# Loading the next chunk's x at the first MLP piece instead of the sixth gates' piece

## The chip, the cores and the metric

The kernel runs on 8 cores of one Trainium2 chip. The batch of 16 sequences is split over the cores, two for each, and the cores share nothing: each runs the same program on its own data. The metric is the device time of the slowest core in microseconds.

## The reference, cut to what matters

One layer of a decoder with two token mixers side by side and an MLP behind them, for x of 16 x 4096 x 1024 in float32:

```python
h = rmsnorm(x, g_mix);  z = h @ w_in                     # 1024 -> 512 + 256 + 128 + 64 + 1024 + 1024
a  = pool_mixer(u_pool, ...)                             # causal means over 2/4/8/16 rows, then 512 -> 1024
bm = mla_mixer(c_q, c_kv, k_rope, cos, sin, ...)         # 8 heads, low-rank q and kv, causal softmax, -> 1024
x = x + (sigmoid(gate_a) * a + sigmoid(gate_b) * bm) @ w_out
x = x + square(relu(rmsnorm(x, g_mlp) @ w_mlp_in)) @ w_mlp_out     # 1024 -> 4096 -> 1024
out = rmsnorm(x, g_final)
```

Matmuls take bf16 operands and sum in fp32.

## The kernel before, in words

**Chunks.** A core's two sequences are cut into 16 chunks of 512 tokens (`N = 16`, `nch = 8` for each sequence). Everything is kept transposed: channels on the 128 partitions, tokens along the free axis. Work of neighbouring chunks is staggered. Iteration i computes, in this order on TensorE: the input projection of chunk i (`z`, 8 tiles), the mixer outputs of chunk i-1 (`mix`), the queries of chunk i, the output projection of chunk i-1 (`wo`, 8 tiles), the gates of chunk i (`g`, 16 tiles, function `gate_tile`, line 504), and then the attention of chunk i with the MLP of chunk i-1 woven in (`mlp_group`: 32 groups of `w1` at line 520, 32 of `w2` at line 535). "Chunk i" below means iteration i.

**Weights.** They do not fit in SBUF. They come in pieces of 128 x 2048 (512 KB in bf16), in a fixed order, the list `RING`: z0 to z3, mix0 to mix5, wo0 to wo3, g0 to g7, w1-0 to w1-15, w2-0 to w2-15. Each goes into one of `NSLOT = 5` slots of `ring` in turn, so piece n can only be issued when TensorE has released piece n-5. One gates' piece serves two tiles of 8 matmuls, and so does a `w1` piece.

**Two queues.** In the first chunks a piece is loaded from the fp32 weights by GpSimd's queue with a cast to bf16 (`by_cast`, line 1329). In one chosen chunk, given by `kept_in`, SP writes the cast piece back to a bf16 copy in HBM (`keep`, line 1388); from the chunk after that, SP loads it from there (line 1381). `kept_in` is 2 for z, 3 for wo, 5 for even and 6 for odd gates' pieces, 2 to 5 for w1 and w2 by the piece's number modulo 4. So in chunks 1 to 4 all gates' pieces are casts, in chunk 5 all are casts and the even ones are also written back, in chunk 6 the odd ones are casts that are written back and the even ones plain loads, and from chunk 7 on every piece is a plain load on SP's queue. A write-back of piece n stands in SP's program behind the issue of piece n+2 and waits for piece n to have landed.

**x.** The activations of two chunks live in `xb[0]` and `xb[1]`, 2 MB each. x of chunk i+1 is loaded in iteration i into the buffer of chunk i-2 (`load_x(..., "n1", i + 1)`, line 1356), from which the norm is computed: ScalarE squares it in four instructions behind MLP groups 5, 9, 13 and 17 (`after_group`, `square`, line 739), TensorE sums at group 21, and VectorE writes `h1` behind groups 24 to 31. Then the same buffer takes x of chunk i again (the reload, at piece w2-2). Before x of chunk i+1 may be loaded, the store of chunk i-2's output must have landed (`o0`/`o1`); that store is issued at piece wo1 (line 1364).

**What sets the order.** `sync_engine` goes through `RING` once; at each piece SP waits for its slot, issues the piece if it isn't a cast, issues a write-back that is due, and then whatever hangs on that piece: positions at z3, the store at wo1, x of the next chunk at g5, the reload at w2-2. SP is in order, so a waiting instruction holds all behind it. `gpsimd_engine` goes through the same list and issues the casts.

Of the kernel before, what the change touches and what calls it, by code (L numbers as in the profile page):

```python
# [166 lines left out]
def emit(n, nseq, nch):  # L167
    S_LEN = nch * T
    N = nseq * nch
# [99 lines left out]
    def nunits(ci):  # L269

        return 4 * (2 * (ci % nch) + 2)
# [80 lines left out]
    def by_cast(i, p):  # L352
        return p[0] != "mix" and i <= kept_in(p)
# [5 lines left out]
    def kept(i, p):  # L359
        return p[0] != "mix" and i == kept_in(p)  # L360
# [990 lines left out]
    def sync_engine(sp):  # L1351
        e = sp.e

        def load_x(b, key, j):
            sem = "x%d" % b
            e.dma_start(out=xb[b][:], in_=x_d[j]).then_inc(S[sem], n.step(sem, (key, j), 16))

        def load_pos(i):
            e.dma_start(out=posi[:], in_=pos_d[0:1, i * T:(i + 1) * T].partition_broadcast(128)).then_inc(S["pos"], n.step("pos", i, 16))

        def store(j):
            sem = "o%d" % (j % 2)
            sp.wait_ge("fin_dve", n.of("fin_dve", (j, 7)))
            e.dma_start(out=out_d[j], in_=buf(j)[:]).then_inc(S[sem], n.step(sem, j, 16))

        def piece(g):
            i, p = RING[g]
            done = ring_done.get(g - NSLOT)
            if done:
                sp.wait_ge(done[0], n.of(*done))  # L1370
            if g >= NSLOT and kept(*RING[g - NSLOT]):
                s = "k%d" % (g % NSLOT)
                sp.wait_ge(s, n.of(s, g - NSLOT))
            if p[0] == "mix":
                sp.wait_ge("mixout", 96)
            else:
                g0 = AT[kept_in(p), p]
                s = "k%d" % (g0 % NSLOT)
                sp.wait_ge(s, n.of(s, g0))
            s = arrival(g)  # L1380
            e.dma_start(out=ring[g % NSLOT][:].rearrange("p a b -> p (a b)"), in_=wsc_d[HOME[p]]).then_inc(S[s], n.step(s, g, 16))

        def keep(g):
            i, p = RING[g]
            s = arrival(g)
            sp.wait_ge(s, n.of(s, g))
            s = "k%d" % (g % NSLOT)
            e.dma_start(out=wsc_d[HOME[p]], in_=ring[g % NSLOT][:].rearrange("p a b -> p (a b)")).then_inc(S[s], n.step(s, g, 16))
# [7 lines left out]
        for g in range(len(RING)):  # L1396
            i, p = RING[g]
            if not by_cast(i, p):
                piece(g)
            if g >= 2 and kept(*RING[g - 2]):  # L1400
                keep(g - 2)
            if p == ("z", 3) and i + 1 < N:
                if i > 0:
                    sp.wait_ge("pv_pe", n.of("pv_pe", (i - 1, nunits(i - 1) - 1, 1)))
                    sp.wait_ge("es_dve", n.of("es_dve", (i - 1, 3, "b")))
                else:
                    sp.wait_ge("rope_dve", n.of("rope_dve", (0, "last")))
                load_pos(i + 1)
            if p == ("wo", 1) and i > 1:
                store(i - 2)  # L1410
            if p == ("g", 5) and i + 1 < N:
                if i == 0:
                    sp.wait_ge("gate_pe", n.of("gate_pe", (0, 5)))
                if i > 1:
                    sem = "o%d" % (i % 2)
                    sp.wait_ge(sem, n.of(sem, i - 2))
                if i == 1:
                    sp.wait_ge("fold_pe", n.of("fold_pe", (1, 11)))
                load_x(i % 2, "n1", i + 1)
            if p == ("g", 5) and i + 1 == N and i > 1:  # L1420
                sem = "o%d" % (i % 2)
                sp.wait_ge(sem, n.of(sem, i - 2))
            if i == 0 and p == ("g", 7):
                flat = stg[:].rearrange("p o j m -> p (o j m)")
                for q in range(6):
                    sp.wait_ge("fold_act", n.of("fold_act", (q // 3, 10)))
                    sp.wait_ge("fold_dve", n.of("fold_dve", (q // 3, 8)))
                    e.dma_start(out=wsc_d[HOME["mix", q]], in_=flat[:, 2048 * q:2048 * (q + 1)]).then_inc(
                        S["mixout"], n.step("mixout", q, 16))
            if (p == ("w2", 2) or (i == 0 and p == ("g", 7))) and i < N:  # L1430
                if i + 1 < N:
                    sp.wait_ge("h1_dve", n.of("h1_dve", (i + 1, 7)))
                load_x(i % 2, "res", i)
# [11 lines left out]
    vector_engine(Engine(nc.vector, S, n))  # L1445
    gpsimd_engine(Engine(nc.gpsimd, S, n))
    sync_engine(Engine(nc.sync, S, n))
    ctx.close()
    return nc
# [26 lines left out]
```

## Time and profile before

| | |
|---|---|
| runs shown | 4522.55, 5052.05, 5206.27 us; median 5052.05 |
| profiled execution | 4524.61 us; span of its slowest core 4523.3 us |
| spans of the eight cores | 4510.4 to 4523.3 us |
| TensorE busy | 4392.0 us, 97% of the span |
| VectorE, ScalarE, GpSimd busy | 63%, 51%, 2% |
| SP's DMA queue | 487.94 MB, 31.8% of 16 DMA engines' span |
| GpSimd's DMA queue | 103.10 MB, 14.1% |
| loads of x | 31 of 2 MB, median 9.1 us from issue to landing |

Times in the views are microseconds from the start of the span of the core shown, which is core 0, the slowest, where no other is named. The DMA share is the mean busy share of the core's 16 DMA engines, and the granted clock (PEclk) is a share of TensorE's full speed. A wait in square brackets behind an instruction says how long its engine was idle before it, and what ended that.

### The profile page before, as it was taken

How to read it: one execution, taken by the hardware profiler on the slowest of the kernel's cores; microseconds unless marked ns; L12 is line 12 of the kernel's file. 1: busy time of each engine (PE TensorE's matmuls, PEld its weight loads, DVE VectorE, ACT ScalarE, POOL GpSimd, SP SyncE). 2: the span in 40 equal slices, each digit the busy share in tenths (PEclk: the TensorE clock that was granted, in tenths of full speed). 3: DMA queues.
4: the chain of work that ended last, by engine and by line, in shares of the span. 5: the costliest groups of instructions: out<-in, count | busy, mean ns of one | idle time of the engine just before them, and what ended most of it. 6: DMA issues, size and time to landing. Idle time of an engine off the chain costs nothing.

```text
span 4523.3 us, 59252 instructions; the slowest of 8 cores (4510.4 to 4523.3 us)
## 1 busy us (share of the span) xinstructions
PE 4392.0 (97%) x21022; PEld 1883.4 (42%) x21448; DVE 2842.8 (63%) x3808; ACT 2304.4 (51%) x3064; POOL 106.8 (2%) x204
## 2 busy tenths in 40 slices
PE   6999999999999999999999999999999999999998
PEld 2344444444444444434444444444444444443333
DVE  5646556566766676776646465656657667766661
ACT  5453527455374474475434444453744646637632
POOL 1011000000000000000000000000000000000000
PEclk9999999999999999999999999999999999999999
DMA  8879776574644522422544443434234233232233
GB/s 159 179 134 193 150 172 129 145 162 121 170 111 117 176 88 81 150 84 71 174 152 168 138 163 119 168 112 160 90 114 154 94 123 116 88 128 80 84 107 135
DMA packets 144577, 594.85 MB, mean 132 GB/s; under 512 B 16416, under 2 KB 16416, under 8 KB 138400
## 3 DMA queue, kind: packets, MB, share of 16 engines
q1 hardware_dynamic: 115488, 487.94, 31.8%
q0 software_dynamic: 28800, 103.10, 14.1%
q8 instruction: 176, 2.88, 0.3%
q14 instruction: 113, 0.93, 0.1%
HBM read 632.19 MB, written 61.87 MB: 153 GB/s over the span
## 4 chain that ended last, share of the span: by engine, by line
PE 87%; DVE 6%; ACT 3%; DMA 2%; issue 2%; SPq 0%; POOL 0%; DVEq 0%; ACTq 0%; POOLq 0%
PE ps L535 20%; PE ps L520 19%; PE ps L573 10%; PE ps L551 9%; PE ps L456 7%; PE ps L558 6%; PE ps L492 5%; PE ps L402 4%; PE ps L504 4%; DVE h L991 2%; DMA ring<-wst 1%; DVE wsum L1062 1%; PE ps L468 1%; ACT PT L790 1%; DMA ring<-wsc 1%
## 5 line engine op out<-in xcount | busy, mean ns | idle before, releaser
L790 ACT ACTIVATE PT<-ps 128x1024 bf16<-128x1024 f32 (+3 forms) x1152 | 1033.0, 948 | 756.1 <-PE ps L558 746.5
L1157 DVE TENSOR_TENSOR es<-es,PT 128x1024 f32<-128x1024 f32 (+3 forms) x1024 | 1151.9, 1125 | 112.0 <-ACT PT L790 87.2
L520 PE MATMUL ps<-h,ring 128*128 128x512 bf16 x3987 | 927.5, 381 | 16.2 <-issue 4.7
L535 PE MATMUL ps<-fT,ring 128*128 128x512 bf16 x4004 | 924.6, 380 | 14.1 <-ACT rs L775 6.7
L520 PEld LDWEIGHTS ps<-h,ring 128*128 128x128 bf16 x4096 | 376.9, 98 | 540.8 <-issue 122.4
L535 PEld LDWEIGHTS ps<-fT,ring 128*128 128x128 bf16 x4096 | 378.5, 98 | 530.0 <-issue 111.7
L573 PE MATMUL ps<-PT,ckvtok 128*128 128x512 bf16 (+2 forms) x2252 | 547.4, 362 | 8.8 <-DVE PT L1127 4.1
L551 PE MATMUL ps<-qabs,ckvn 128*128 128x512 bf16 (+3 forms) x2256 | 547.9, 362 | 8.1 <-ACT PT L790 4.4
L1189 DVE TENSOR_TENSOR fT<-rb 128x512 bf16<-128x512 f32 x256 | 177.2, 692 | 601.2 <-ACT rb L810 601.0
L739 ACT ACTIVATE sq<-xb 128x1024 bf16<-128x1024 f32 x192 | 201.7, 1052 | 577.6 <-DVE xb L1195 324.9
L504 PE MATMUL ps<-h,ring 128*128 128x512 bf16 x2009 | 452.0, 382 | 16.5 <-DMA ring<-wst 9.1
L1195 DVE TENSOR_TENSOR xb<-ps,xb 128x512 f32<-128x512 f32 x128 | 88.5, 692 | 553.3 <-PE ps L535 553.0
L810 ACT ACTIVATE rb<-ps 128x512 f32<-128x512 f32 x512 | 303.7, 597 | 177.9 <-PE ps L520 161.1
L573 PEld LDWEIGHTS ps<-PT,ckvtok 128*128 128x128 bf16 x2304 | 225.5, 98 | 265.8 <-DVE PT L1127 7.8
L558 PE MATMUL ps<-qr,krT 64*128 64x512 bf16 (+3 forms) x2304 | 328.8, 364 | 1.3
L551 PEld LDWEIGHTS ps<-qabs,ckvn 128*128 128x128 bf16 x2304 | 222.1, 98 | 253.1 <-ACT PT L790 15.9
L504 PEld LDWEIGHTS ps<-h,ring 128*128 128x128 bf16 x2048 | 200.8, 98 | 261.7 <-issue 21.7
L456 PE MATMUL ps<-qabs,ring 128*128 128x512 bf16 x1003 | 242.1, 382 | 1.2
L402 PE MATMUL ps<-h,ring 128*128 128x512 bf16 x1002 | 235.3, 380 | 5.3 <-DVE h L991 3.9
L991 DVE SCALAR_TENSOR_TENSOR h<-xb,cols_s,nrstd 128x512 bf16<-128x512 f32 x256 | 179.5, 745 | 96.2 <-ACT nrstd L748 96.2
L849 ACT ACTIVATE gts<-ps,bgh 128x512 bf16<-128x512 f32 x256 | 163.0, 698 | 130.2 <-PE ps L504 126.5
L492 PE MATMUL ps<-yT,ring 128*128 128x512 bf16 x1003 | 222.7, 379 | 1.8 <-DVE xb L1115 0.6
(102 smaller groups left out, 2910.7 us busy)
## 6 DMA issues: line engine op xcount, KB each, us to landing
ring<-wsc SPq DMA_DIRECT2D x676, 512.0 KB, 3.6
ring<-wst POOLq DMA_DIRECT2D x188, 512.0 KB, 6.7
xb<-x SPq DMA_DIRECT2D x31, 2048.0 KB, 9.1
out<-xb SPq DMA_DIRECT2D x15, 2048.0 KB, 8.7
wsc<-ring SPq DMA_DIRECT2D x48, 512.0 KB, 5.2
posi<-pos SPq DMA_DIRECT2D x16, 256.0 KB, 4.0
wsc<-stg SPq DMA_DIRECT2D x6, 512.0 KB, 4.2
xb<-x SPq DMA_DIRECT2D x4, 512.0 KB, 9.5
```

The lines of the kernel that those rows point to most:

```text
L402: m = e.matmul(out=bank(b), lhsT=sl[:, 8 * (t % 2) + kc, :], rhs=h1[:, kc, :], start=(kc == 0), stop=(kc == 7))
L456: m = e.matmul(out=bank(b), lhsT=sl[:, t % 16, :], rhs=rhs, start=(q == 0), stop=(q == k - 1))
L492: m = e.matmul(out=bank(b), lhsT=sl[:, 8 * (o % 2) + kc, :], rhs=yT[:, kc, :], start=(kc == 0), stop=(kc == 7))
L504: m = e.matmul(out=bank(b), lhsT=sl[:, 8 * ab + kc, :], rhs=h1[:, kc, :], start=(kc == 0), stop=(kc == 7))
L520: m = e.matmul(out=bank(b), lhsT=sl[:, 8 * (k % 2) + kc, :], rhs=h2[:, kc, :], start=(kc == 0), stop=(kc == 7))
L535: m = e.matmul(out=bank(b), lhsT=sl[:, 8 * (r % 2) + kc, :], rhs=fT[:, 8 * r + kc, :], start=(r == 0 and kc == 0), stop=(r == 3 and kc == 7))
L551: m = e.matmul(out=ps[:, 2 * x + h, off:512], lhsT=ckvn[:, 128 * kb:128 * (kb + 1)], rhs=qabs[:, 2 * p + h, off:512], start=True, stop=False)
L558: e.matmul(out=ps[:, 2 * x + h, off:512], lhsT=krT[64 * h:64 * (h + 1), 128 * kb:128 * (kb + 1)], rhs=qr[64 * h:64 * (h + 1), p, off:512], ...
L573: m = e.matmul(out=ps[:, 4 + h, off:512], lhsT=ckvtok[:, kb, :], rhs=PT[(2 * d + x) % NPT][:, h, off:512], start=(kb == 0), stop=(kb == 2 ...
L790: act.at(e.activation(out=PT[u % NPT][:, :, off:512], in_=ps[:, 2 * x:2 * x + 2, off:512], func=AF.Exp, scale=SCALE), "s_pe", n.of("s_pe", ...
L810: act.at(e.activation(out=rb[k % 3][:], in_=bank(fbank(k)), func=AF.Relu), "m1_pe", n.of("m1_pe", (j, k))).then_inc(S["relu_act"], n.step( ...
L1157: dve.at(e.tensor_tensor(out=es[:, :, off:512], in0=es[:, :, off:512], in1=P[:, :, off:512], op=ALU.add), "es_dve", n.of("es_dve", before) ...
```

## The change

In iterations 1 and later, the load of the next chunk's x, with the waits in front of it, hangs on piece w1-0 instead of g5. Iteration 0 has no MLP pieces and keeps g5. Nothing else differs: the same loads, buffers and semaphores.

```diff
-            if p == ("g", 5) and i + 1 < N:
+            if p == (("w1", 0) if i > 0 else ("g", 5)) and i + 1 < N:
                 if i == 0:
                     sp.wait_ge("gate_pe", n.of("gate_pe", (0, 5)))
                 if i > 1:
                     sem = "o%d" % (i % 2)
                     sp.wait_ge(sem, n.of(sem, i - 2))
                 if i == 1:
                     sp.wait_ge("fold_pe", n.of("fold_pe", (1, 11)))
                 load_x(i % 2, "n1", i + 1)
```

## Rows read from the trace of the kernel before

**Rows 1.** The page: busy time, share of the span and instructions by engine.
```profile
PE 4392.0 (97%) x21022; PEld 1883.4 (42%) x21448; DVE 2842.8 (63%) x3808; ACT 2304.4 (51%) x3064; POOL 106.8 (2%) x204
```

**Rows 2.** The page: the chain of waits that ended last, by engine.
```profile
PE 87%; DVE 6%; ACT 3%; DMA 2%; issue 2%; SPq 0%; POOL 0%; DVEq 0%; ACTq 0%; POOLq 0%
```

**Rows 3.** Waits of TensorE, whole span: total, times, longest.
```profile
PE ps L504 <- DMA ring<-wst: 9.1, 4, 4.5
```

**Rows 4.** Timeline of TensorE: start, duration, instructions, idle time before; chunks 3, 5, 6.
```profile
675.19 3.47 PE L504 MATMUL ps<-h,ring 128*128 128x512 bf16 x8 [4.49 <-DMA ring<-wst]
...
1235.09 12.20 PE L504 MATMUL ps<-h,ring 128*128 128x512 bf16 x47 [2.73 <-DMA ring<-wst]
1247.64 3.40 PE L504 MATMUL ps<-h,ring 128*128 128x512 bf16 x15 [0.35 <-DMA ring<-wst]
...
1551.61 9.20 PE L504 MATMUL ps<-h,ring 128*128 128x512 bf16 x31 [4.55 <-DMA ring<-wsc]
```

**Rows 5.** DMA issues from 1215 to 1216 us (chunk 5): size, us to landing.
```profile
ring<-wst POOLq DMA_DIRECT2D x1, 512.0 KB, 8.3
```

**Rows 6.** DMA issues from 1218.5 to 1218.99 us (chunk 5).
```profile
xb<-x SPq DMA_DIRECT2D x1, 2048.0 KB, 15.9
...
ring<-wst POOLq DMA_DIRECT2D x1, 512.0 KB, 16.1
```

**Rows 7.** DMA issues from 1533.8 to 1534.5 us (chunk 6, behind x).
```profile
ring<-wsc SPq DMA_DIRECT2D x1, 512.0 KB, 17.6
```

**Rows 8.** DMA issues from 2203.5 to 2205 us (chunk 8, behind x).
```profile
ring<-wsc SPq DMA_DIRECT2D x1, 512.0 KB, 7.3
```

**Rows 9.** Windows: stretch, busy time by engine, PEclk, DMA share, GB/s.
```profile
675.00:680.00 5.00, 4.81 (x15) 1.89 (x16) 0.00 (x0) 0.95 (x2) 0.00 (x0) 0.66 1.03 163
1220.00:1225.00 5.00, 4.95 (x24) 2.25 (x23) 2.71 (x5) 1.06 (x1) 0.53 (x1) 1.00 1.03 305
...
1550.00:1555.00 5.00, 3.39 (x9) 1.18 (x10) 4.53 (x11) 0.00 (x0) 0.00 (x0) 0.50 1.00 387
```

**Rows 10.** Timeline of SP's queue in chunk 8: x, and piece w1-0.
```profile
2200.99 0.39 SPq L1356 DMA_DIRECT2D xb<-x  x1
...
2211.15 0.32 SPq L1381 DMA_DIRECT2D ring<-wsc  x1
```

**Rows 11.** Timeline of ScalarE in chunk 8: first square of the next x.
```profile
2240.97 1.04 ACT L739 ACTIVATE sq<-xb 128x1024 bf16<-128x1024 f32 x1
```

**Rows 12.** Line 1356, the 31 loads of x: issue to landing.
```profile
DMA to landing us min/median/max: 7.5/9.1/20.4
```

**Rows 13.** The page: DMA queues, packets, MB, share of 16 engines.
```profile
q1 hardware_dynamic: 115488, 487.94, 31.8%
q0 software_dynamic: 28800, 103.10, 14.1%
```

**Rows 14.** Timelines of GpSimd and TensorE, chunk 3: cast of w1-1, its first use.
```profile
688.17 0.53 POOL L1329 DMA_DIRECT2D ring<-wst  x1 [6.24 <-PE ps L504]
...
704.53 1.90 PE L520 MATMUL ps<-h,ring 128*128 128x512 bf16 x8
```

**Rows 15.** Spans and granted clocks of cores.
```profile
core 0: 4523.3 us, clock 0.993
core 1: 4510.4 us, clock 0.994
...
core 3: 4522.3 us, clock 0.993
```

**Rows 16.** Waits of TensorE from 640 to 1600 us: core 1, then core 3.
```profile
PE ps L504 <- DMA ring<-wst: 6.6, 4, 3.3
...
PE ps L504 <- DMA ring<-wst: 9.3, 4, 4.5
PE ps L504 <- DMA ring<-wsc: 3.3, 1, 3.3
```

**Rows 17.** Timeline of TensorE on core 7, chunk 8, behind the reload of x.
```profile
2298.62 3.61 PE L535 MATMUL ps<-fT,ring 128*128 128x512 bf16 x16 [0.98 <-DMA ring<-wsc]
```

## The prediction

> **What bounds the kernel now.** I read the head of the page first: TensorE is busy 4392.0 us of a span of 4523.3 [rows 1], and in the chain that ended last it holds 87% [rows 2]. Only what takes an idle or a slow stretch away from TensorE, or gives it a new one, can move the end. Next come TensorE's own waits: its gate tiles waited 9.1 us for pieces that come as casts, in four places [rows 3]. The timeline then shows where these lie, and one more behind a plain piece [rows 4]: 4.49 us in chunk 3 (at 675.19), 2.73 and 0.35 us in chunk 5 (1235.09 and 1247.64), 4.55 us in chunk 6 (1551.61). The fourth of the casts, 1.6 us (9.1 less these three), is at the start of the kernel and stays. From chunk 7 on, core 0's TensorE never waits for a weight piece, with x loaded at the sixth gates' piece each time and nobody waits for x.
>
> What these three chunks share: weight pieces still come through GpSimd's queue as fp32 to bf16 casts, are written back by SP, and x is issued just ahead. In chunk 5 the cast issued before x landed in 8.3 us [rows 5]; the one issued together with it took 16.1, and x 15.9 [rows 6]. It is the cast issued at 1218.87 whose landing at 1235.0 ends the wait. In chunk 6 the piece behind x took 17.6 [rows 7], in a late chunk 7.3 [rows 8]. The DMA share is 1.00 to 1.03 in these stretches [rows 9]. After the longer waits the granted clock falls to the lower of its two levels (1.2 instead of 2.4 GHz) for part of the next slice, 0.66 and 0.50 as a mean [rows 9]: in chunk 3 eight matmuls take 3.47 us, where fifteen otherwise take 3.40 [rows 4].
>
> **The change part by part.** It removes and adds nothing: the same 31 loads of x are issued. The 12 loads of chunks 3 to 14 move. In chunks 1 and 2 SP has nothing between the two places (gates' and first MLP pieces are casts there), chunk 0 keeps its place and chunk 15 loads no next x.
> - *What moves past what.* In chunks 7 to 14 x is issued behind pieces g6, g7 and w1-0 instead of ahead of them, three pieces later: 2211.15 instead of 2200.99 us in chunk 8, 10.2 us [rows 10]. On GpSimd's queue nothing moves, but its casts share the DMA engines: g6, g7 get free of x, the casts behind w1-0 get it. The wait that goes with the load (the store of the chunk before last must have landed) moves along, and 10 us later it can only be shorter. Cost 0.
> - *Is x in time?* Its first reader is ScalarE's square after MLP group 5. The tightest is chunk 8, at 2240.97 [rows 11]: 29.8 us after the new issue. x takes 9.1 us as a median, 20.4 at most [rows 12]. 9.4 us are left even so. Cost 0; if that cover were gone only ScalarE would wait, and TensorE needs the result 15 groups later.
> - *The gate waits.* By its queue's share, one MB costs 16 engines 31.8% x 4523.3 / 487.94 = 2.95 us on SP's queue, and 14.1% x 4523.3 / 103.10 = 6.19 us as a cast [rows 13]. So x is 6.2 us of DMA work, a cast 3.2, a write-back or a plain piece 1.5. While the engines are full, everything behind x lands some 6.2 us earlier without it. That is more than each wait: 4.5, 2.7 and 4.55. Waits gained: 4.49 + 2.73 + 0.35 + 4.55 = 12.1 us. The low clock: 0.34 below full over 5 us loses 1.7 us of work in chunk 3; the slice after the wait of chunk 5 reads the same 0.66; in chunk 6, 0.50 from 1551.61 to 1555 loses 1.7 [rows 9]. Together 5.1, and 17.2 us for core 0.
> - *Do they go whole?* The eight casts of a gates' stage are 8 x 3.2 us of DMA, in chunk 5 with four write-backs 8 x 3.2 + 4 x 1.5 = 32 us, against TensorE's eight pieces at 3.4 us each (10.2 us for three, [rows 10]), 27 us. So chunks 3 and 5 stay close to their limit without x. In chunk 5 SP also issues x only after g6 landed, for its write-back; the last cast, g7, is then still on the way and shares the engines. I put back 1 us in chunk 3, 1.5 in chunk 5. The bounds are 0 and the old waits.
> - *New waits at the first MLP pieces.* Here the trace of before has no such row. In chunk 3 w1-1 is a cast, issued at 688.17 and used at 704.53 [rows 14]: 16.4 us of lead. Beside x a cast took 16.1 [rows 6], with more casts ahead of it than here, and a plain piece 17.6 [rows 7]. The nearest row is the 16.1, the farther bound 17.6, so 0 to 1.2 us a chunk for the three chunks with casts, 3 to 5; I take 0.5 each, 1.5. In chunks 6 to 14 the piece behind x took 7.3 [rows 8] with the same lead. I take 0. A gain cannot hide there, since TensorE does not wait there now.
>
> Sum for core 0: -17.2 + 1 + 1.5 + 1.5 = -13.2 us. But the time is that of the slowest core. Cores 0 and 3 are the two slow ones, core 1 the fastest at 4510.4 [rows 15]; core 1 waited 6.6 us for pieces and core 3 9.3 + 3.3 [rows 16]. Taken off, with 5.1 of low clock on core 3 as on core 0, they stand at 4503.8 and 4504.6: the spread of the spans is mostly these waits. So the slowest core lands near 4506.1 with all gone, and 4 us above that with what I put back: a span of 4510.1. The profiled execution's time is 1.3 us above its span (4524.61), so 4511 us, 0.3% less.
>
> How that stands to the runs shown: they lie 15% apart for one kernel (4522.55, 5052.05, 5206.27). The profiled execution belongs with the shortest; nothing in its trace says what the others had. My sum speaks for executions like it.
>
> **A rule weighed.** Casts issued just after x land late while the DMA share is 1.03 [rows 6, 9], so the engines had work and were not starved. The Trainium skill (SBUF — State Buffer, SBUF: two separate sides) says that a DMA issued from GpSimd can stand still because VectorE, in a two-port mode, keeps GpSimd from writing the descriptors, and that the DMA engines then sit idle. By that rule the late casts would have nothing to do with x and the sum would be 0; the share speaks against it.
>
> **The rivals.**
> 1. *The waits stay or only change place.* The engines are full without x too (casts and write-backs), so g4 comes late all the same, or w1-1 waits behind x what g4 waited before. For it: 32 us of DMA against 27 of TensorE, and the DMA share is still 1.03 in chunk 3 at 675 to 680, when x has all but landed [rows 9]. Against it: 8.3 before x and 16.1 with it [rows 5, 6]. Time: 4518 to 4526. The rule on GpSimd's descriptors would end here also. Chance 0.22.
> 2. *Slower.* In every chunk w1-1 and w1-2, behind x in SP's queue, miss their group; price as in chunk 6, 4.55 + 1.7 us, in 12 chunks 75 us: 4524.6 - 17.2 + 75 = 4582. For it: on core 7 a piece behind the reload of x in chunk 8 held TensorE 0.98 us [rows 17], so such a load can reach the path. It decides once the piece behind x takes over 16.4 us; in late chunks it took 7.3 [rows 8]. A milder form (1 us a chunk) gives 4519. The Trainium skill (DMA: Bandwidth & Descriptors, Queues, rings and completion order) says that each DMA engine takes turns between the queues it has work for; by it x slows the casts beside it, not only what stands behind it, which the two queues of [rows 6] bear out. Chance 0.06, of which 0.02 over 2%.
> 3. *Nothing moves,* since the gates' pieces and x are issued far ahead anyway. That holds for chunks 7 to 14 and is in the sum; for chunks 3, 5 and 6 [rows 4] exclude it. Chance 0.04, time 4523 to 4526.
>
> **How the numbers follow.** Forecast 0.68: 4511, own range 4501 (all waits gone, and the other cores' small ones) to 4519. With rivals 1 and 3 the mechanism's range is 4501 to 4526. The time reported may, like the 5052.05 shown, be a median of executions some of which are longer for reasons outside the change; two of three were. More than 2 in 10 would be left out without them, so the range on record reaches to the longest shown, 5206. Over 2% (91 us, about what a measurement of this kernel can tell from no change) is beyond all waits for pieces there are: faster 0.02, within 0.95, slower 0.03.
>
> **What would show it.** On core 0, gate tiles without waits for pieces at 675, 1235 and 1551 us; clock near 1.00 behind them; casts g4 to g7 of chunk 5 landing in about 10 us; x issued behind w1-0 and landing before its square. The spans of the cores within 5 us of each other. Waits at the first MLP groups over 1 us, above all of w1-1, would show rival 1 or 2; g4 of chunk 5 still taking 16 us without x beside it would show that x was not the cause. A run over 4530 among undisturbed ones would prove me wrong.

## The result, and the profile after

The changed kernel's time is 0.9973 times the time before, with a 95% interval of 0.9962 to 0.9983: about 12 us less (8 to 17, worked out on 4524.6 us). Within 2% it is no change, and clear of zero all the same. A second set of rounds gave 0.9973 (0.9962 to 0.9984). The medians over 20 runs each, 4572.88 us after and 4739.59 before, can't be compared: in some executions of either kernel the four cores of one die, in a few those of both, run at a lower granted clock (times up to 5397.44 us after and 5394.82 us before), and the ratio and every count of cores below leave such executions and dies out. The profiled execution took 4514.01 us, against 4524.61.

The head of the page and the chain of waits, of the changed kernel:

```profile
PE 4420.5 (98%) x21448; PEld 1881.2 (42%) x21448; DVE 2842.4 (63%) x3808; ACT 2304.0 (51%) x3064; POOL 106.9 (2%) x204
...
PE 88%; DVE 6%; ACT 3%; DMA 2%; issue 1%; POOL 0%; DVEq 0%; SPq 0%; ACTq 0%; POOLq 0%
```

TensorE's busy time isn't to be read against [rows 1]: that trace lacks some matmul records (21022 of 21448), this one has them all.

The spans of the cores:

```profile
core 0: 4511.3 us, clock 0.994
core 1: 4505.1 us, clock 0.994
core 2: 4512.7 us, clock 0.993
core 3: 4504.1 us, clock 0.995
...
core 6: 4502.5 us, clock 0.995
```

Core 0 went from 4523.3 to 4511.3 us and core 3 from 4522.3 to 4504.1, core 1 only from 4510.4 to 4505.1 [rows 15]. Core 2, which had the fewest waits before (4.2 us in the gates of chunks 3 and 6), gained nothing (4511.3 before, 4512.7 after) and is the slowest now.

TensorE's waits on core 0 from 600 to 4350 us, from the list of who waited for whom (total, times, longest):

```profile
PE ps L520 <- DMA ring<-wsc: 2.0, 1, 2.0
...
PE ps L535 <- DMA ring<-wsc: 1.5, 1, 1.5
```

All gate waits of [rows 4] are gone on core 0. Two others stand in their place, at a w1 group (line 520) and at a w2 group (line 535). The timeline of core 0 shows where:

```profile
1250.73 1.89 PE L520 MATMUL ps<-h,ring 128*128 128x512 bf16 x8 [1.98 <-DMA ring<-wsc]
...
2292.22 3.61 PE L535 MATMUL ps<-fT,ring 128*128 128x512 bf16 x16 [1.54 <-DMA ring<-wsc]
```

The first is piece w1-1 in chunk 5, two groups into the MLP; the second lies in chunk 8 behind the reload of x, where core 7 had one before [rows 17].

The DMA issues of chunk 5 on core 2, each from a narrow window (size, us to landing): the cast of g4, issued at 1216.05, then x, issued at 1233.55, then w1-1, issued at 1237.15.

```profile
ring<-wst POOLq DMA_DIRECT2D x1, 512.0 KB, 8.5
...
xb<-x SPq DMA_DIRECT2D x1, 2048.0 KB, 13.3
...
ring<-wsc SPq DMA_DIRECT2D x1, 512.0 KB, 14.3
```

On this core the cast of g4 had taken 15.1 us beside x. On core 0 it had taken 16.1 [rows 6] and takes 9.3 now:

```profile
ring<-wst POOLq DMA_DIRECT2D x1, 512.0 KB, 9.3
```

The casts of g5, g6 and g7 behind it on core 0 went from 16.2, 16.5 and 18.0 us to 9.5, 10.7 and 12.2. The DMA engines are as full as before [rows 9]; core 2 after:

```profile
1220.00:1225.00 5.00, 5.00 (x25) 2.25 (x23) 0.68 (x2) 0.61 (x1) 0.62 (x2) 1.00 1.11 211
1230.00:1250.00 20.00, 19.88 (x94) 8.26 (x92) 14.17 (x22) 12.81 (x20) 0.53 (x1) 1.00 1.01 286
```

(Columns as in [rows 9]: the last three are granted clock, DMA share and GB/s.) So in chunk 5 x did not find idle DMA engines at its new place either. It found pieces that TensorE needs later.

### The profile page after: what moved, and what is told of

Its sections match the earlier page's. It is cut to its first block, busy times and chain, and to the rows that moved or that the text cites. A ratio compares the mean times of both kernels' runs of the same rounds, so it can differ in the third digit from the quotient of the medians.

```text
span 4512.7 us, 59678 instructions; the slowest of 8 cores (4502.5 to 4512.7 us)
## 1 busy us (share of the span) xinstructions
PE 4420.5 (98%) x21448; PEld 1881.2 (42%) x21448; DVE 2842.4 (63%) x3808; ACT 2304.0 (51%) x3064; POOL 106.9 (2%) x204
## 3 DMA queue, kind: packets, MB, share of 16 engines
q0 software_dynamic: 28800, 103.10, 14.3%
## 4 chain that ended last, share of the span: by engine, by line
PE 88%; DVE 6%; ACT 3%; DMA 2%; issue 1%; POOL 0%; DVEq 0%; SPq 0%; ACTq 0%; POOLq 0%
PE ps L535 20%; PE ps L520 19%; PE ps L573 10%; PE ps L551 10%; PE ps L456 7%; PE ps L558 6%; PE ps L492 5%; PE ps L402 4%; PE ps L504 4%; DVE h L991 2%; DVE wsum L1062 1%; PE ps L468 1%; DMA ring<-wst 1%; ACT PT L790 1%; PE ps L479 1%
## 5 line engine op out<-in xcount | busy, mean ns | idle before, releaser
L535 PE MATMUL ps<-fT,ring 128*128 128x512 bf16 x4096 | 935.4, 380 | 6.5 <-ACT rs L775 6.5
L573 PE MATMUL ps<-PT,ckvtok 128*128 128x512 bf16 (+3 forms) x2304 | 553.1, 363 | 5.7 <-DVE PT L1127 4.1
L551 PEld LDWEIGHTS ps<-qabs,ckvn 128*128 128x128 bf16 x2304 | 221.8, 98 | 253.8 <-ACT PT L790 16.2
```

The source lines that it names most:

```text
L535: m = e.matmul(out=bank(b), lhsT=sl[:, 8 * (r % 2) + kc, :], rhs=fT[:, 8 * r + kc, :], start=(r == 0 and kc == 0), stop=(r == 3 and kc == 7))
L551: m = e.matmul(out=ps[:, 2 * x + h, off:512], lhsT=ckvn[:, 128 * kb:128 * (kb + 1)], rhs=qabs[:, 2 * p + h, off:512], start=True, stop=False)
L573: m = e.matmul(out=ps[:, 4 + h, off:512], lhsT=ckvtok[:, kb, :], rhs=PT[(2 * d + x) % NPT][:, h, off:512], start=(kb == 0), stop=(kb == 2 ...
```

## The experiments

The theory after the result: the gain comes from chunks 3, 5 and 6 alone, where x's 6.2 us of DMA work stood among casts and pieces that the gates need every 3.4 us. Against it stand a gain spread over all chunks, casts that are late for a reason of their own, and a price for late x. The table gathers what the profiles show. Waits of TensorE for pieces are means over the eight cores, in us; for the kernel marked with *, over cores 0 to 3. Each ratio is to the kernel before.

| kernel | gates of 3 | gates of 5 | gates of 6 | w1-1 of 5 | w2 of 8 | ratio (95%) |
|---|---|---|---|---|---|---|
| before | 4.15 | 2.97 | 2.00 | 0 | 0.18 | 1 |
| changed | 0.54 | 0 | 0 | 1.01 | 0.65 | 0.9973 (0.9962 to 0.9983) |
| only_3_5_6 * | 0 | 0 | 0 | 1.48 | 0.47 | 0.9963 (0.9948 to 0.9979) |
| only_late | 4.20 | 2.44 | 1.63 | 0 | 0.53 | 1.0025 (0.9995 to 1.0054) |
| half_at_g5 | 1.75 | 1.22 | 0.45 | 0 | 0.47 | 0.9963 (0.9946 to 0.9979) |
| eighth_at_w1_0 | 0.05 | 0 | 0 | 0 | 0.88 | 0.9969 (0.9956 to 0.9982) |
| w1_2_early | 0.42 | 0 | 0 | 0 | 0.76 | 0.9958 (0.9934 to 0.9983) |
| quarters | 0.18 | 0 | 0 | 0 | 0.98 | 0.9965 (0.9947 to 0.9983) |
| quarters_both | 0.28 | 0 | 0 | 0 | 0 | 0.9962 (0.9945 to 0.9979) |
| w1_6 | 0 | 0 | 0 | 0 | 0.34 | 1.0004 (0.9993 to 1.0015) |

**only_3_5_6.** The move in three of the chunks alone.

```diff
-            if p == (("w1", 0) if i > 0 else ("g", 5)) and i + 1 < N:
+            if p == (("w1", 0) if i in (3, 5, 6) else ("g", 5)) and i + 1 < N:
```

> Only the loads of chunks 3, 5 and 6 move to the first MLP piece; chunk 4 and chunks 7 to 14 keep the sixth gates' piece. Theory (2 MB of DMA work taken out from in front of casts and plain pieces while the DMA engines are full): the whole gain is here, ratio 0.997, some 12 us less than before; the gate waits of 4.5, 3.1 and 4.6 us of core 0 are gone. Rival (the gain is spread over all chunks, or is a matter of when x arrives): about a quarter of it, 3 us. Rival (the low clock in chunk 8 of the changed kernel comes from its moved load): here chunk 8 keeps a clock of 1.00.

The whole gain is here: 0.9963, and its interval reaches over the changed kernel's 0.9973. The gate waits are 0. A low clock in chunk 8 is there on three of the four cores counted (core 0: 0.79 and 0.87 in the slices from 2210 us), though the load of chunk 8 was not moved: that move isn't needed for it.

**only_late.** The move in chunk 4 and from chunk 7 on.

```diff
-            if p == (("w1", 0) if i > 0 else ("g", 5)) and i + 1 < N:
+            if p == (("w1", 0) if i == 4 or i > 6 else ("g", 5)) and i + 1 < N:
```

> Only the loads of chunk 4 and of chunks 7 to 14 move; chunks 3, 5 and 6 keep theirs. Theory: ratio 1.000 within 1 to 2 us, and the gate waits of chunks 3, 5 and 6 are all there. Rival (spread gain): 9 us less. Rival (slower, pieces behind a late x): 1 to 2 us in each of nine chunks, 9 to 18 us more.

No gain: 1.0025 (0.9995 to 1.0054), and the gate waits are as before. TensorE on cores 2 and 3, from 640 to 1600 us:

```profile
PE ps L504 <- DMA ring<-wst: 9.6, 6, 5.0
...
PE ps L504 <- DMA ring<-wst: 6.9, 2, 4.9
```

No gain can be seen from nine of the twelve moved loads; the two kernels together say it from both sides. The interval leaves room for some 2 us of gain at most, or for a loss.

**half_at_g5.** The old place, with half the bytes in the three chunks. The rest of x is left out, so the output of those chunks is not the reference's.

```diff
         def load_x(b, key, j):
             sem = "x%d" % b
+            if key == "n1" and j - 1 in (3, 5, 6):
+                e.dma_start(out=xb[b][:, 0:4, :], in_=x_d[j, :, 0:4, :]).then_inc(...)
+                return
```

> The place of the kernel before, but in chunks 3, 5 and 6 only half of the next x is loaded (1 MB; the rest of the output of those chunks is not the reference's). By the theory x is 6.2 us of DMA work in front of the pieces and half of it 3.1 us: gate waits on core 0 of about 4.5 - 3.1 = 1.4 us in chunk 3, 0 to 0.5 in chunk 5, 1.5 in chunk 6, ratio about 0.998. Rival (casts late because GpSimd can't write descriptors beside VectorE, or because the engines are full without x): waits as before, 4.5, 3 and 4.5 us, ratio 1.000.

The waits fall from 9.1 to 3.4 us a core with the place unchanged. That speaks for the work of x in front of the pieces, and against casts that are late by themselves. Core by core, the old waits less 3.1 us leave 1.9 us as a mean; 3.4 were measured, so the size of the step was right to a factor of two. The time was not as expected: 0.9963, as good as the whole move, where I had written 0.998. Core 0 shows one reason. It still waits, 1.05 and 1.89 us in chunk 3, but in two pieces, and the granted clock stays at 1.00 behind them (timeline, then windows with the columns of [rows 9]):

```profile
671.24 1.89 PE L504 MATMUL ps<-h,ring 128*128 128x512 bf16 x8 [1.05 <-DMA ring<-wst]
676.96 13.33 PE L504 MATMUL ps<-h,ring 128*128 128x512 bf16 x61 [1.89 <-DMA ring<-wst]
```

```profile
675.00:680.00 5.00, 3.11 (x16) 1.42 (x16) 5.00 (x8) 4.99 (x8) 0.53 (x1) 1.00 1.03 149
680.00:685.00 5.00, 5.00 (x25) 2.27 (x24) 4.73 (x6) 2.25 (x4) 0.42 (x1) 1.00 1.03 186
```

No core has a low clock in chunks 3, 5 and 6 of this kernel, where seven of eight had one in at least one of them before. Here half the load also never competes anywhere else, and the wait at w1-1 is 0. That these two make up for the waits that are left fits the time, but no run takes them apart.

**eighth_at_w1_0.** The changed kernel with 256 KB of x in chunks 3, 5 and 6; again the output of those chunks isn't the reference's.

```diff
+            if key == "n1" and j - 1 in (3, 5, 6):
+                e.dma_start(out=xb[b][:, 0:1, :], in_=x_d[j, :, 0:1, :]).then_inc(...)
+                return
```

> The changed kernel, but in chunks 3, 5 and 6 only an eighth of the next x is loaded (256 KB; the rest of the output of those chunks is not the reference's). Theory: what waits the changed kernel has left in these chunks (1.0 us a core at w1-1 in chunk 5, 0.5 us in the gates of chunk 3) come from x only in part: the one at w1-1 goes to 0, the one in the gates of chunk 3, where x isn't issued yet, stays. Ratio 0.996. Rival (the wait at w1-1 is the write-back's and the last cast's): 1 us a core stays there.

The wait at w1-1 goes from 1.0 to 0 on all cores, so it was x's. Of the 0.5 us in the gates of chunk 3, 0.05 is left; in the second profile of the changed kernel it was 0.03 with x whole, so that wait varies from execution to execution and isn't settled by this. One premise of the expectation was wrong: x is issued before that wait. On core 2 of the changed kernel, where the wait was longest, the cast of g7 in chunk 3 is issued at 674.52 us and x at 677.83, with w1-0, a plain load by then. The cast took 15.5 us:

```profile
690.12 5.30 PE L504 MATMUL ps<-h,ring 128*128 128x512 bf16 x16 [2.43 <-DMA ring<-wst]
```

But casts of g7 behind which a whole x was issued took 9.9 to 15.5 us over the cores of both profiles, those with an eighth of it 9.9 to 13.4. So x can have a share in this wait; none is shown. The reload of chunk 8, untouched, shows on core 0 with 2.87 us:

```profile
2286.00 5.30 PE L535 MATMUL ps<-fT,ring 128*128 128x512 bf16 x16 [2.87 <-DMA ring<-wsc]
```

**w1_2_early.** x two pieces later still in chunks 3 to 6.

```diff
-            if p == (("w1", 0) if i > 0 else ("g", 5)) and i + 1 < N:
+            if p == (("w1", 2 if 3 <= i <= 6 else 0) if i > 0 else ("g", 5)) and i + 1 < N:
```

> As the changed kernel, but in chunks 3 to 6 x hangs on the third MLP piece, two pieces later. Theory: the wait of 1.7 us for the second MLP piece in chunk 5 is due to x issued just ahead of it, and goes; no new one, since the MLP pieces are used more slowly than the gates'. 1 to 2 us less than the changed kernel, ratio 0.9965 to 0.997. Rival (w1-1 is late because of the write-back of g6 and the last cast, not x): the wait stays at 1.5 to 2 us.

The wait at w1-1 is gone on every core and no other came. In chunk 3 the edit moves nothing: w1-1 and w1-2 are casts there, SP has nothing to wait for, and x still follows the cast of g7 by 3.3 us (675.96 and 679.27 us on core 2), so the 0.42 us of waits in those gates are no surprise. The time, 0.9958 (0.9934 to 0.9983), can't be told from the changed kernel's.

**quarters and quarters_both.** x in four loads behind w1-0 to w1-3; in the second kernel the reload, too, in four behind w2-2 to w2-5.

```diff
+            if q is not None:
+                e.dma_start(out=xb[b][:, 2 * q:2 * q + 2, :], in_=x_d[j, :, 2 * q:2 * q + 2, :]).then_inc(...)
+                return
...
-                load_x(i % 2, "n1", i + 1)
+                load_x(i % 2, "n1", i + 1, 0 if i > 0 else None)
+            if i > 0 and i + 1 < N and p in (("w1", 1), ("w1", 2), ("w1", 3)):
+                load_x(i % 2, "n1", i + 1, p[1])
...
-                load_x(i % 2, "res", i)
+                load_x(i % 2, "res", i, 0 if i > 0 else None)
+            if 0 < i < N and p in (("w2", 3), ("w2", 4), ("w2", 5)):
+                load_x(i % 2, "res", i, p[1] - 2)
```

> The changed kernel with the next x in four loads of 512 KB, behind w1-0, w1-1, w1-2 and w1-3. Theory: each piece then stands behind 1.6 us of x and not 6.2; the wait at w1-1 in chunk 5 (1.7 to 2.0 us on four cores) goes, all else stays, 1 to 2 us less than the changed kernel, ratio 0.996. Rival (later x is late for its square): ScalarE waits for x in chunk 8, and the time is above the changed kernel's.

> As the kernel with quarters, and the reload of x too in four loads, behind w2-2 to w2-5. Theory: the wait of 1.5 to 2.0 us at a w2 piece in chunk 8, behind the reload on three of eight cores, goes too; the slowest core gets another 1 to 2 us, ratio 0.9955 to 0.996. Rival (that wait is not the reload's): it stays, ratio as with quarters.

Both did what they were made for: with the first the wait at w1-1 is 0 everywhere, with the second the wait in chunk 8 is 0 on all eight cores, in both of its profiles. Core 0 from 1600 to 2330 us of the first kernel still has

```profile
PE ps L535 <- DMA ring<-wsc: 2.0, 1, 2.0
```

and that line is missing in the second.

**w1_6.** How late may x be?

```diff
-            if p == (("w1", 0) if i > 0 else ("g", 5)) and i + 1 < N:
+            if p == (("w1", 6) if i > 0 else ("g", 5)) and i + 1 < N:
```

> The next x hangs on the seventh MLP piece in every chunk from 1 on. It tests whether a late x costs TensorE anything. As the prediction says, only ScalarE would wait in chunk 8 (x issued some 4 us before the square wants it, 9 us to land: 5 to 6 us) and TensorE would not: ratio 0.997. Against it: ScalarE is in order, the relu of the next groups stands behind that square, and TensorE has two banks for MLP groups, so it stops 3 to 4 us in chunk 8 and 1 to 3 us in chunks 1, 3 to 6 and 9, with low clock behind the longer ones: 5 to 15 us more than the changed kernel, ratio 0.998 to 1.001.

The ratio is 1.0004 (0.9993 to 1.0015): the gain is lost whole. On core 7, from the list of waits over the span:

```profile
PE ps L520 <- ACT rb L810: 15.5, 3, 7.3
```

Chunk 8 of that core, on ScalarE, TensorE and in windows (columns as in [rows 9]):

```profile
2242.07 1.06 ACT L739 ACTIVATE sq<-xb 128x1024 bf16<-128x1024 f32 x1 [7.75 <-DMA xb<-x]
```

```profile
2243.76 3.57 PE L520 MATMUL ps<-h,ring 128*128 128x512 bf16 x8 [7.28 <-ACT rb L810]
```

```profile
2240.00:2245.00 5.00, 1.24 (x4) 0.45 (x5) 0.69 (x1) 2.66 (x4) 0.00 (x0) 0.59 0.57 234
2245.00:2250.00 5.00, 5.00 (x21) 1.90 (x20) 1.97 (x5) 1.10 (x2) 0.00 (x0) 0.73 0.01 3
```

x was issued at 2230.06. ScalarE waits for it with its square, the relu of the next group stands behind the square, and TensorE waits for the bank that this relu would have emptied. Of ScalarE's 7.75 us TensorE loses 7.28, and then runs at a low clock. On this core it happens in chunks 2 (5.05 us), 8 and 9 (3.19 us). The other seven cores have the same three waits; over all eight the means are 4.9, 4.5 and 1.8 us, 11.2 together, which is most of the gain of 12 that is lost.

**The same rounds once more.** The changed kernel, w1_2_early and quarters_both in the same rounds, each against the kernel before.

> The changed kernel once more, on the same chip and in the same rounds as the two below: ratio 0.997, waits of about 1 us a core at w1-1 in chunk 5, and a low clock in chunk 8 on some cores.

> The kernel with x at the third MLP piece in chunks 3 to 6, against the changed kernel in the same rounds. Theory: it has no wait at w1-1, so it is 1 to 2 us faster, too little to be told from it for certain. Rival: the same time, since the slowest core is set by waits at the start and by the low clock in chunk 8.

> Both loads of x in quarters, in the same rounds. Theory: no wait for a piece in chunks 5, 6 and 8, 2 to 4 us faster than the changed kernel. Rival: as above, the same time within 1 us.

Ratios 0.9973 (0.9962 to 0.9984), 0.9971 (0.9955 to 0.9987) and 0.9966 (0.9951 to 0.9981). The executions behind these ratios have medians of 4512.8, 4511.1 and 4509.6 us (nine, five and five of them): quarters_both is 3 us under the changed kernel, 0.07%, which is less than the intervals of 0.11 to 0.16% to either side resolve. It is the version with the fewest waits, and its lead in time is likely rather than shown. w1_2_early is no faster than the changed kernel in what can be measured.

## Why the prediction was right and where it was wrong

**The figure on record against the shown median: wrong.** The step is "how that stands to the runs shown". The sum gave a factor of 0.997, and I applied it to the profiled execution alone and put 4511 on record beside a shown median of 5052.05. Read against that median it says 10.7% less, which no step of the sum supports; the measured ratio is 0.9973. Times far above the profiled execution's come with both kernels and say nothing of the change. The factor, 5037 us on that median, should have been the forecast, and the range should have been that of the factor. Widening the range to 5206 covered for this and told nothing of the change.

**The mechanism: as forecast in chunks 3, 5 and 6, and not complete.** Sum and measurement for the profiled core 0: -13.2 us forecast, 4523.3 to 4511.3 = -12.0 measured. That the two lie so close is in part luck. Set side by side where the queries of each chunk start (line 479), the changed kernel is 2.3 us behind at the start of chunk 3, gains 6.4, 2.7 and 6.6 us by way of chunks 3, 5 and 6, loses 3.4 in chunk 8, and gains 2.0 in the last chunk, where core 0 before has one more slice at a low clock (0.66 at 4350 us). The +3.4, the +2.3 and the -2.0 have no term in the sum, and the 2.5 us put back in the gates did not come on this core.
- *What moves past what.* Shown by only_3_5_6 and only_late. In chunk 8 on core 2 x is issued at 2199.08 and its square starts at 2230.07, 31 us later, as the 29.8 said.
- *The gate waits.* On core 0 12.1 us were to go and went. half_at_g5 shows that the amount of x in front of the pieces sets them.
- *Do they go whole?* I put back 1 us in chunk 3 and 1.5 in chunk 5. On core 0 both are 0; as means over the cores chunk 3 kept 0.54 in one profile and 0.03 in the other, chunk 5 nothing in either. The term of chunk 5 was too large: 32 us of DMA against 27 of TensorE said it could not keep up, and I take it that the pieces already loaded ahead covered the difference; no run separates that. What I expected at g7 of chunk 5 came two pieces later.
- *New waits at the first MLP pieces: mis-sized.* I took 0.5 us in each of chunks 3 to 5 and set the bound at 1.2. Measured are 0 in chunks 3 and 4 and 1.98 in chunk 5 on core 0, and up to 2.12 us in the second profile. The lead was shorter than the 16.4 us of [rows 14]. On core 2 w1-1 is issued at 1237.15 and TensorE wants it at 1250.0, 12.9 us later; it took 14.3. It is issued so late because its slot held g4, which is written back in this chunk: that write-back, issued at 1224.59, had to land first. From the DMA issues and from SP's own waits between 1228 and 1240 us on core 2:
```profile
wsc<-ring SPq DMA_DIRECT2D x1, 512.0 KB, 12.5
```

```profile
SPq L139 <- DMA wsc<-ring: 2.1, 1, 2.1
```

1224.59 + 12.5 is 1237.1, the issue of w1-1. The price was near my row (14.3 to 16.6 us over the cores, up to 17.1 in the second profile, against 16.1), but the cover was read from chunk 3, where w1-1's slot holds a piece that isn't written back, and applied to chunk 5.
- *The low clock.* What it cost in chunks 3, 5 and 6 of core 0 went: the slices around the old waits read 1.00 now. The 5.1 us were some 0.5 too few, since the slice from 1555 us (0.90) belongs to chunk 6 too. What I had no term for is a low clock in chunk 8. Core 0 after, in windows (columns as in [rows 9]):

```profile
2215.00:2220.00 5.00, 2.92 (x17) 1.11 (x16) 0.82 (x3) 4.94 (x8) 0.00 (x0) 0.97 0.30 105
2220.00:2225.00 5.00, 5.00 (x17) 1.94 (x16) 2.10 (x5) 2.02 (x5) 0.00 (x0) 0.69 0.00 0
```

The wait in front of it, after and then before, and the slice that answers to it before:

```profile
2218.01 0.39 PE L551 MATMUL ps<-qabs,ckvn 128*128 128x256 bf16 x2 [1.75 <-ACT PT L790]
...
2231.43 0.39 PE L551 MATMUL ps<-qabs,ckvn 128*128 128x256 bf16 x2 [1.73 <-ACT PT L790]
```

```profile
2230.00:2235.00 5.00, 3.24 (x19) 1.44 (x20) 2.23 (x5) 4.80 (x9) 0.00 (x0) 1.00 0.33 105
```

Behind the same wait of TensorE for ScalarE core 0 before kept 1.00, there and in the next slice. The loss is 0.03 and 0.31 of 5 us, 1.7. A low clock in this place shows on two of eight cores before, six of eight after (in both profiles), three of four in only_3_5_6, six of eight in only_late and two of eight in half_at_g5. So it comes without the move of chunk 8's load, and as well without the moves of chunks 3, 5 and 6; what brings it stays open. With the wait of 1.5 us at w2 it makes most of the 3.4 us lost in chunk 8.
- *The slowest core.* The forecast span was 4510.1, the measured one is 4512.7. That the spans would lie within 5 us of each other was wrong: 4502.5 to 4512.7, 10.2 us, against 12.9 before. The gate waits explain why cores 0 and 3 were slow, and both fell, by 12.0 and 18.2 us. The sum took cores 0, 1 and 3 for all eight: core 2 gained nothing, with 2.43 us left in the gates of chunk 3 and a slice at 0.66 behind it, and 1.67 us at w1-1. What is left differs from core to core: these waits, those of the first 150 us, and the low clock in chunk 8 and at the end.
- *If x's cover were gone, only ScalarE would wait.* Wrong in mechanism, and without effect on the sum, since the cover held. w1_6 shows TensorE waiting 7.28 of ScalarE's 7.75 us. The 15 groups until the norm's sum are no cover: the square shares ScalarE's order with the relu of every group.

**The rivals.** The first, that the waits stay or change place, holds in one chunk and to a third: 2.97 us left the gates of chunk 5 and 1.01 came at w1-1. By the rule of the Trainium skill (SBUF — State Buffer, SBUF: two separate sides), under which VectorE in a two-port mode keeps GpSimd from writing descriptors, casts would be late whatever x does. It is ruled out as the main cause: with half of x the waits fell from 9.1 to 3.4 us. The second rival, late x in every chunk, did not come at w1-0; w1_6 puts it at the seventh piece, with a price of 0.3% (1.0004 against 0.9973) and not the 75 us I worked out. Its mechanism is another: not pieces behind x, but ScalarE in front of its relus. The third fell in chunks 3, 5 and 6 and held in the other nine. By the rule of the Trainium skill (DMA: Bandwidth & Descriptors, Queues, rings and completion order) that each DMA engine takes turns between its queues, x slows casts on another queue. The trace agrees that it does: the cast of g4 took 16.1 us beside x and 9.3 without on core 0, 15.1 and 8.5 on core 2.

## What to carry to other kernels

A large load that nobody waits for still has a place in time: it belongs where the small loads beside it have the longest lead before use, and here splitting it over several places took the waits behind it to 0, with no gain in time that could be told for certain. Check its deadline on the engine that reads it first, and ask what stands behind that reader in the same engine, since its wait becomes theirs. State a small change as a factor with an interval, and read lead and price from the stage to which they are applied.

## What the runs showed of the hardware

Halving the load in front of the pieces gave as much time as moving it whole, though 3.4 us of waits a core were left in the three chunks against 1.6. Waits of 1 to 2 us in chunk 3 left the granted clock at 1.00 (core 0 of half_at_g5), while the one of 4.49 us before it was followed by a slice at 0.66 [rows 4, 9], and so was the one of 2.43 us on core 2 of the changed kernel. But a wait of 1.7 us in chunk 8 is followed by a low clock in some executions and not in others, so the length of a wait alone doesn't decide.
